# DeltaNet steps of a hybrid trunk: block copies moved from VectorE to ScalarE, and ScalarE's queue reordered

## The edit

`masked` and `finished` leave VectorE's queue and enter ScalarE's, as activations that copy with a scale; the mask of level 0 becomes a per-partition scale, one activation for each half of the columns. In ScalarE's step both decays come after both exponentials of the row sums and their `finished` copies, and the products of the modulation come last.

```diff
@@ -1350,23 +1350,60 @@
                     decay(k, L[k], bank(2 * (k % 3)), False)
                 if k:
                     gather(k - 1)
+            def masked(k, level):
+
+                d = k % 2
+                act.wait_ge(sem("Z"), z_count(k // 2, level, d))
+                if level:
+                    nc.scalar.activation(z64[d][0:H64, :, :], bank(2 * d + 1, 2 * P)[0:H64].rearrange("p (h t) -> p h t", t=H64),
+                                         ACT.Copy, scale=-1.0).then_inc(sem("zs"), 1)
+                    return
+                if k < 2:
+                    act.wait_ge(sem("unit"), 4)
+                z = bank(2 * d + 1, 2 * P).rearrange("p (h r x) -> p h r x", h=HEADS, r=2)
+                for r in range(2):
+                    c = H64 * r + B32
+                    i = nc.scalar.activation(all_high32(zs[d])[:, :, r, :], z[:, :, r, :], ACT.Copy, scale=const[:, C_M64, c:c + 1])
+                i.then_inc(sem("zs"), 1)
+
+            def finished(k):
+
+                d = k % 2
+                rows, t = (slice(H64, P), X_of(k)[H64:P, :, 0:H64]) if d else (slice(0, H64), XT_of(k)[0:H64, :, H64:P])
+                act.wait_ge(sem("dF"), k + 1)
+                act.wait_ge(sem("Xa"), 2 * k + 1 + d)
+                nc.scalar.activation(t, bank(2 * d, 2 * P)[rows].rearrange("p (h t) -> p h t", t=H64), ACT.Copy).then_inc(sem("XF"), 1)
+
+            for d in range(2):
+                masked(d, 0)
+            for d in range(2):
+                masked(d, 1)
+            for d in range(2):
+                finished(d)
             for s in range(NT):
-                k = 2 * s
+                k, more = 2 * s, s < NT - 1
                 act.wait_ge(sem("rp"), k + 2)
                 nc.scalar.activation(flat(rvb[1]), bank(5), ACT.Copy).then_inc(sem("rv1"), 1)
+                if more:
+                    for d in range(2):
+                        masked(k + 2 + d, 0)
                 act.wait_ge(sem("vnp"), k + 1)
                 nc.scalar.activation(flat(vnb[0]), bank(4), ACT.Copy).then_inc(sem("vn0"), 1)
-                for j in DN_MODS[s]:
-                    act.wait_ge(sem(f"mod_in{slot_of(j)}"), landed(j))
-                    products(mraw_c[slot_of(j)])
-                if s < NT - 1:
+                if more:
+                    for d in range(2):
+                        masked(k + 2 + d, 1)
                     for e in (k + 2, k + 3):
                         act.wait_ge(sem("gc"), rows_count(e, True))
                         if e >= 6:
                             act.wait_ge(sem("o"), e - 5)
                         nc.scalar.activation(flat(qg[e % 2]), bank(4 + e % 2), ACT.Exp).then_inc(sem("egr"), 1)
-                        if e >= 4:
+                        finished(e)
+                    if k >= 2:
+                        for e in (k + 2, k + 3):
                             decay(e, tb[e % 2], bank(4 + e % 2), True)
+                for j in DN_MODS[s]:
+                    act.wait_ge(sem(f"mod_in{slot_of(j)}"), landed(j))
+                    products(mraw_c[slot_of(j)])
 
             act.wait_ge(sem("oe"), 8)
             for h in range(HEADS):
@@ -1763,20 +1800,6 @@
                 V.transpose(fin[g][:, :], tinv[:, :].rearrange("p (c i) -> p i c", i=B32)).then_inc(sem("inv"), 1)
                 V.transpose(gat[g][:, :], tinv[:, :]).then_inc(sem("inv"), 1)
 
-            def masked(k, level):
-
-                d = k % 2
-                dve.wait_ge(sem("Z"), z_count(k // 2, level, d))
-                if level == 0:
-                    if k < 2:
-                        dve.wait_ge(sem("unit"), 4)
-                    mask = C(C_M64).rearrange("p (r x) -> p r x", r=2)[:, :, B32:H64]
-                    V.tensor_tensor(all_high32(zs[d]), bank(2 * d + 1, 2 * P).rearrange("p (h r x) -> p h r x", h=HEADS, r=2),
-                                    mask.unsqueeze(1).to_broadcast([P, HEADS, 2, B32]), ALU.mult).then_inc(sem("zs"), 1)
-                else:
-                    V.tensor_scalar(z64[d][0:H64, :, :], bank(2 * d + 1, 2 * P)[0:H64].rearrange("p (h t) -> p h t", t=H64),
-                                    -1.0, None, ALU.mult).then_inc(sem("zs"), 1)
-
             def joined(k):
 
                 d = k % 2
@@ -1784,14 +1807,6 @@
                 V.tensor_tensor(all_high32(XT_of(k)), all_high32(XT_of(k)), bank(2 * d + 1, 2 * P).rearrange("p (h r x) -> p h r x", h=HEADS, r=2), ALU.add).then_inc(sem("Xa"), 1)
                 dve.wait_ge(sem("dT"), 2 * k + 2)
                 V.tensor_tensor(all_low32(X_of(k)), all_low32(X_of(k)), bank(2 * d, 2 * P).rearrange("p (h r x) -> p h r x", h=HEADS, r=2), ALU.add).then_inc(sem("Xa"), 1)
-
-            def finished(k):
-
-                d = k % 2
-                rows, t = (slice(H64, P), X_of(k)[H64:P, :, 0:H64]) if d else (slice(0, H64), XT_of(k)[0:H64, :, H64:P])
-                dve.wait_ge(sem("dF"), k + 1)
-                dve.wait_ge(sem("Xa"), 2 * k + 1 + d)
-                V.tensor_copy(t, bank(2 * d, 2 * P)[rows].rearrange("p (h t) -> p h t", t=H64)).then_inc(sem("XF"), 1)
 
             def decayed_keys(k):
 
@@ -1856,25 +1871,16 @@
             inverted(0)
             gathered(1)
             for d in range(2):
-                masked(d, 0)
-            for d in range(2):
                 decayed_keys(d)
             eliminate_part(0)
             for d in range(2):
                 joined(d)
-            for d in range(2):
-                masked(d, 1)
             eliminate_part(1)
-            for d in range(2):
-                finished(d)
             for s in range(NT):
                 k, n0, more = 2 * s, CHUNK_ORDER[0][s], s < NT - 1
                 dve.wait_ge(sem("rp"), k + 1)
                 V.tensor_tensor(rvb[0][:, :, :], pbank(4), per(6, n0, 0), ALU.mult).then_inc(sem("rv0"), 1)
                 intra(k)
-                if more:
-                    for d in range(2):
-                        masked(k + 2 + d, 0)
                 if s < 2:
                     eliminate_part(2 + 4 * s)
                 dve.wait_ge(sem("vnp"), k + 2)
@@ -1890,16 +1896,12 @@
                 new_state(k)
                 if s < 2:
                     eliminate_part(4 + 4 * s)
-                if more:
-                    for d in range(2):
-                        masked(k + 2 + d, 1)
                 out_part(k + 1)
                 new_state(k + 1)
                 if s < 2:
                     eliminate_part(5 + 4 * s)
                 if more:
                     for d in range(2):
-                        finished(k + 2 + d)
                         decayed_keys(k + 2 + d)
             def norm_weights():
                 dve.wait_ge(sem("mod_done"), 2 * PAIRS)
```

## The computation

```python
def chunk_gated_delta(k, v, g, beta, s0, q=None):
    gc = cumsum(g)
    decay = where(incl, exp(gc[..., :, None] - gc[..., None, :]), 0)
    kb = k * beta[..., None]
    lower = where(strict, einsum('id,jd->ij', kb, k) * decay, 0)
    tmat = solve_triangular(eye + lower, eye)
    u = tmat @ (v * beta[..., None])
    w = tmat @ (kb * exp(gc)[..., None])
    # then, chunk by chunk:
    v_new = u - w @ s
    o = (q * exp(gc)) @ s + (where(incl, q @ k.T * decay, 0)) @ v_new
    s = s * exp(g_last) + (k * exp(g_last - gc)).T @ v_new

# beside it, needed only later in the kernel:
mod = silu(c) @ mod_w[layer] + mod_b[layer]
```

## Baseline

| | |
|---|---|
| median of 3 executions | 1714.5 us (1708.43 to 1717.0) |
| profiled execution, its own time | 1705.51 us |
| span of its profile | 1703.7 us |
| TensorE busy, matmuls | 1567.3 us (92%) |
| VectorE busy | 859.9 us (50%) |
| ScalarE busy | 668.2 us (39%) |
| GpSimd busy | 370.0 us (22%) |
| mean granted TensorE clock | 0.943 |

### Profiler output for the unedited kernel

How to read it: one execution, slowest core, us unless ns; L and a number is a source line. 1 busy time by engine, 2 the same in 40 slices (tenths; PEclk the granted TensorE clock), 3 DMA queues, 4 the chain that set the end, 5 groups by cost and what they waited for, 6 DMA issues and landing times.

```text
span 1703.7 us, 19832 instructions
## 1 busy us (share of the span) xinstructions
PE 1567.3 (92%) x7752; PEld 1281.3 (75%) x7752; DVE 859.9 (50%) x1150; ACT 668.2 (39%) x1044; POOL 370.0 (22%) x257
## 2 busy tenths in 40 slices
PE   8899896678968886999999999999999999999997
PEld 2688786578965554868888888868887788888886
DVE  2745424786626775665444444463456644444222
ACT  2444537223337884324333332232233443333221
POOL 3037502337855662400000001100013000000000
PEclk9999898689975997989999999999998999999998
DMA  8325610000152544113233322303322233332221
GB/s 339 117 69 181 166 62 1 1 26 25 51 161 87 161 136 99 54 46 102 96 98 98 96 90 94 116 26 123 99 74 75 75 99 98 98 98 93 87 92 50
DMA packets 153907, 160.18 MB, mean 94 GB/s; under 512 B 11383, under 2 KB 151144, under 8 KB 152808
## 3 DMA queue, kind: packets, MB, share of 16 engines
q1 hardware_dynamic: 153344, 158.95, 29.1%
q10 hardware_dynamic: 488, 0.18, 0.0%
HBM read 157.03 MB, written 2.10 MB: 93 GB/s over the span
## 4 chain that ended last, share of the span: by engine, by line
PE 74%; DVE 11%; ACT 6%; POOL 5%; issue 2%; DMA 1%; SPq 0%; DVEq 0%; ACTq 0%; POOLq 0%
PE ps L507 18%; PE ps L508 18%; PE ps L509 18%; ACT mod_raw_c L1246 2%; POOL mod_raw_e L2165 2%; DVE blocks_inv L1758 2%; DVE sub_prod L1755 1%; PE ps L966 1%; POOL mod_raw_c L2165 1%; PE ps L562 1%; PE ps L968 1%; PE ps L967 1%; DVE w_lo L1546 1%; PE ps L923 1%; PE ps L620 1%
## 5 line engine op out<-in xcount | busy, mean ns | idle before, releaser
L1546 DVE TENSOR_TENSOR w_lo<-w_raw,w_hi 128x2048 fp32r<-128x2048 f32 x100 | 234.1, 2341 | 492.1 <-ACT w_hi L1192 492.1
L507 PE MATMUL ps<-h_hi,w_hi 128*128 128x512 f32 x968 | 378.5, 391 | 2.2 <-DVE w_lo L1546 2.2
L508 PE MATMUL ps<-h_lo,w_hi 128*128 128x512 f32 x968 | 377.6, 390 | 0.0
L509 PE MATMUL ps<-h_hi,w_lo 128*128 128x512 f32 x968 | 377.4, 390 | 0.0
L1192 ACT ACTIVATE w_hi<-w_raw 128x2048 fp32r<-128x2048 f32 x100 | 191.3, 1913 | 314.5 <-PE ps L509 271.4
L507 PEld LDWEIGHTS ps<-h_hi,w_hi 128*128 128x128 f32 x968 | 182.3, 188 | 40.5 <-DVE w_lo L1546 2.7
L509 PEld LDWEIGHTS ps<-h_hi,w_lo 128*128 128x128 f32 x968 | 182.3, 188 | 38.2
L508 PEld LDWEIGHTS ps<-h_lo,w_hi 128*128 128x128 f32 x968 | 182.3, 188 | 37.2
L2280 POOL TENSOR_TENSOR sum_acc_y<-sum_acc_y,sum_y 128x512 f32<-128x512 f32 x18 | 27.1, 1504 | 588.8 <-ACT sum_y L1430 588.8
L2165 POOL TENSOR_TENSOR mod_raw_c<-mod_raw_c 128x1024 f32<-128x1024 f32 (+2 forms) x84 | 127.1, 1514 | 70.0 <-ACT mod_raw_c L1246 65.5
L507 PE MATMUL ps<-mid_hi,w_hi 128*128 128x512 f32 x338 | 132.9, 393 | 0.0
(11 more groups left out here) (351 smaller groups left out, 2658.8 us busy)
## 6 DMA issues: line engine op xcount, KB each, us to landing
w_raw<-in_ffn_w_up SPq DMA_DIRECT2D x44, 1024.0 KB, 5.1
mod_raw_c<-in_mod_w SPq DMA_DIRECT2D x28, 1024.0 KB, 5.4
w_raw<-in_ffn_w_down SPq DMA_DIRECT2D x16, 896.0 KB, 4.9
mod_raw_e<-in_mod_w SPq DMA_DIRECT2D x12, 1024.0 KB, 5.3
w_raw<-in_sc_w_in SPq DMA_DIRECT2D x12, 1024.0 KB, 5.1
w_raw<-in_hyb_w_in SPq DMA_DIRECT2D x9, 1024.0 KB, 7.8
mod_raw_a<-in_mod_w SPq DMA_DIRECT2D x8, 1024.0 KB, 16.2
w_raw<-in_ffn_w_down SPq DMA_DIRECT2D x8, 1024.0 KB, 5.3
```

What stands on the lines that cost most here:

```text
L507: mm(dst, hi, xh[:, k0 + k, :], start=first and k == 0, stop=False)
L508: mm(dst, hi, xl[:, k0 + k, :], start=False, stop=False)
L509: i = mm(dst, lo, xh[:, k0 + k, :], start=False, stop=last and k == nk - 1)
L1546: V.tensor_tensor(wlo[s][:, :], raw[s][:, :], f32(whi[s][:, :]), ALU.subtract).then_inc(sem("w_lo"), 1)
```

## On the chip

New time over old: 1.0298, so slower.

| | before | changed |
|---|---|---|
| median of four executions | 1714.22 us (1708.43 to 1717.0) | 1764.57 us (1761.13 to 1766.67) |
| the profiled execution, span | 1705.51 us, 1703.7 us | 1761.13 us, 1759.3 us |
| mean granted TensorE clock | 0.943 | 0.929 |

The ratio is 1.0298, 95% interval 1.0278 to 1.0318: 50 us slower. The change moved the work as its diff says: in the page of the changed kernel VectorE has 36 instructions less than its 1150 before and 16.8 us less busy time, ScalarE 17.0 us more.

What follows compares the result with a forecast made beforehand. TensorE was taken to set the pace from the third DeltaNet step on, the chain of waits running through its matmuls. Late products 58 us, slower clock 8, less 4 of relief: +62 us; predicted 1775 us, between 1757 and 1791.

Steps and rivals of the forecast that it cites:

- The queue argument: DeltaNet scan: late products hold GpSimd's sums, these hold dn_kg in its queue, TensorE's L790 waits; 58 us over five steps.
- steps 2 and 3: Scan steps with one pair of modulation products: the next first state product (L790) starts 13 us later in each.
- Step 4: Scan step with two pairs of modulation products: about 42 us against 26.5, 16 us more.
- step 1: Scan step with slack behind VectorE's elimination: pays about 8 us, an estimate.
- The slower clock after the waits: TensorE after each new wait: matmul pairs at 0.43 us instead of 0.22 may add 8 us.
- Step 0: First scan step, with slack behind VectorE's elimination: pays about 8 us, an estimate.
- VectorE's relief: First two scan steps, where VectorE also eliminates: six copies a step taken off it, credited 4 us there.
- my chain: End of a scan step: exponentials, finished copy, two decays, products, sums, dn_kg, then L790, 13 us later than at 448.31.

## Afterwards

### Why the prediction was right

The main cause of the measured 50 us (1714.22 to 1764.57 us) is the place of the modulation products in ScalarE's queue. Each of the scan's steps carries one or two pairs of them as side work. At the end of the step they start behind the decay exponentials; GpSimd has their sums ahead of the scaling of the next step's keys in its own queue, and TensorE's first state product waits for those keys. That wait grew from 4.5 to 59.9 us. With the products put back and everything else of the change kept, the kernel took 1715.28 us; with the products moved last and nothing else changed, 1767.86 us beside 1711.89 us before. With the keys put ahead of the sums on GpSimd, and the products still last, it took 1742.8 us and that wait was gone; 31 us stayed, and its profile has them in other work that the late sums hold (the expansion of the triangular blocks, 11.5 us of TensorE's waiting, and in the last step the reductions) and in slower matmuls after those waits.

Point by point:

- The queue argument held, link by link. For steps 2 and 3 I summed two decays of 1.79 us, products of 3.29 us, sums of 4.95 us and keys of 1.25 us, for a state product 13 us later. It waited 12.4 us for the keys at the end of each, and the two steps grew by 13.8 and 14.5 us, with the slower clock in them. Step 4, with two pairs, was forecast at 16 more and grew by 17.6 us; step 1, a rough 8, by 11.3 us.
- The slower clock after the waits was put at 8 us. From the first state product of a step to the matmuls behind it (449.35 to 455.03 us in step 3, against 424.07 to 427.65 us before) the five stretches behind the waits took together 30.7 us instead of 20.0, so the slower matmuls cost 10.7 us. The term was right in kind and somewhat small.
- Step 0 was mis-sized. I had it pay 8 us and credited 4 us of VectorE's relief to steps 0 and 1; in fact it became 1.7 us shorter. Its time went three ways. With the copies alone moved to ScalarE it fell from 33.7 to 29.8 us. With the whole change but the keys ahead of the sums it fell to 26.9 us: the sums no longer ran beside the elimination, and TensorE's wait for the state that VectorE writes behind it was 3.2 us instead of 6.5. The keys behind the sums, as the change has them, took 5.1 us back, to 32.0.
- The decays behind both exponentials were part of my chain. With the products put back the state product waited 1.8 us for them in each of two steps; with the decays put back as well the median was 4.7 us lower (1715.28 and 1710.54 us), but the intervals of these two kernels overlap, so their price stays uncertain. Where the products are last they and the copies do lengthen the chain: the wait for the keys at the end of steps 2 and 3 was 10.2 us with the products moved alone, and 12.4 us with the whole change.
- The forecast of +62 us (which makes 1776.5 us; I had stated 1775) was above the measured 50 us. In the profiles the five steps that have a successor grew by 55.5 us (135.9 to 191.4) and the spans by 55.6 us. Steps 1 to 4 grew by 57 us, where I had 50, and 8 for the clock; most of what was too much in the profiles lay in step 0. That the four steps together came out so close is in part luck: TensorE's waiting for the keys grew by 9.7 us in step 1, forecast at 8, and by 14.5 in step 4, forecast at 16. The 5 us between the growth in the profiles and that of the medians are where the profiled executions lie: the one of the kernel before was 8.7 us under its median, the one of the changed kernel 3.4 us. Single executions differ by this much ahead of the scan: the first masked block begins at 324.3 to 330.3 us in the six profiles, with the same code in front of it.

What the change gave VectorE bought little. VectorE had 16.8 us less busy time, but with the copies alone moved step 0, where VectorE eliminates, became 3.9 us shorter and steps 1 to 4 together 3.8 us longer. That kernel took 0.9995 of the time before (0.9971 to 1.0019). The 4 us that I had credited for steps 0 and 1 were there in step 0 and were lost again behind it.

### What to carry to other kernels

Before work without a deadline is moved to the end of one engine's step, read the queue of the engine that consumes it: if what the critical engine needs next stands behind that consumer, the work has a deadline after all, and a busy share of 21% (GpSimd here) says nothing about it. Where such work must be late, its consumer has to go behind the critical operations in every queue it passes, and everything that then stands behind it has to be checked too: with the keys alone put first, some 30 of the 50 us stayed.

### What the runs showed of the hardware

I had not expected operations of VectorE's elimination to take almost six times as long beside GpSimd's sums. The same operation (a subtraction on 128x255 elements) in step 0, in the timeline of VectorE before and after the change:

```profile
359.26 2.45 DVE L1758 TENSOR_TENSOR blocks_inv<-blocks_inv,sub_prod 128x255 f32<-128x255 f32 x1
```

```profile
357.82 0.42 DVE L1795 TENSOR_TENSOR blocks_inv<-blocks_inv,sub_prod 128x255 f32<-128x255 f32 x1
```

Before, GpSimd had started its sums 0.35 us earlier:

```profile
358.91 4.78 POOL L2165 TENSOR_TENSOR mod_raw_c<-mod_raw_c 128x1024 f32<-128x1024 f32 x3
```

The slow operation ended at 361.71 us, 0.3 us after the first of GpSimd's three additions did (361.43). After, the sums began at 367.19 us, behind the elimination of that step. With the products put back the 2.45 us were there again. The Trainium skill, "GPSIMD Engine Reference", section "8. Key points", says that GpSimd shares its SBUF interfaces with VectorE and that they contend where a VectorE instruction has two SBUF inputs, which this one has; the traces agree, and put 2.45 against 0.42 us on it. Whether the shared interface is what slows it was not tried by itself.
